# A transformer block on eight cores: the decay loop of its linear attention is overlapped by one step, and the background weight conversion is spread anew

## The chip, the cores and the metric

The kernel runs on the eight cores of one Trainium2 chip, one batch element to a core, with the same program on each and no exchange between them. The metric is the device time of the slowest core, in microseconds (us). A core has five engines that run their own instruction streams and meet at semaphores: TensorE (PE, matrix products into PSUM), VectorE (DVE), ScalarE (ACT), GpSimd (POOL, which also issues the DMAs that convert a type) and SyncE (SP, DMAs alone).

## The reference

The block computes, for x of 2048 tokens by 1024 per core:

```python
h = rms_norm(x, g1)
proj = h @ w_in          # gla q, k, v, output gate, two low-rank decays of 16, mla q, kv, rope
# group A: gated linear attention in both directions, 4 heads, dk 64, dv 128, chunks of 64
lg_f = log_sigmoid(g_lr_f @ gk_fwd_w + gk_fwd_b) / 16        # (S, 4*64); lg_b alike
b = cumsum(g within the chunk)                                # inclusive
q_rel = q * exp(b - b[mid]);  k_rel = k * exp(b[mid] - b)     # mid = 31
o = masked(q_rel k_rel^T) v + q exp(b) S;  S = exp(b_last) S + (k exp(b_last - b))^T v
# backward direction: the same on the flipped sequence, without the diagonal
gla = rms_norm(o_fwd + o_bwd) * silu(g_gate)
# group B: multi-head latent attention, 8 heads, softmax over all 2048 tokens
x = x + concat(gla, mla) @ w_out
x = x + hierarchical_moe(rms_norm(x, g2))   # 4 groups x 8 experts, top 1 then top 2
```

The 32 experts' weights come in float32 and are used in bfloat16.

## The kernel before

**Stages.** All compute engines leave a stage together (`stage_end`). The projection stage goes over 16 tiles of 128 tokens and leaves the normed input transposed in `hT`, keys and queries of the softmax attention in `khT` and `qhT`, and values. The second stage holds two parts, of which this change is in the first: the gate part (`pe_gate`, `act_gate`, `dve_gate`, `pool_gate`), then softmax attention with the linear attention's recurrence woven into it (`pe_att` and the others), 262 steps of one 128x1024 exponential. The third computes the output projection, adds x, routes; the last runs the experts.

**The decay loop.** It has eight steps `n = 2g + hp`: `g` is a group of 512 tokens, `hp` a half of the 256 channels. For each new `g`, PE computes the low-rank decays (eight products, 32 output partitions, into bank 0), which ACT copies to `lrT` (float32). Then for both directions `d_`:

- PE: z from `waug` and `lrT`, a float32 product, into bank 1 or 2 (L653); then the products of q (L658, bank 3 or 4) and k (L663, bank 5 or 6), eight each.
- ACT: `Gt = exp(-z + bias)` (L689), `Gt = ln(1 + Gt)` (L691), that is minus the log decay times 16.
- DVE: a scan `Ft` of it within chunks of 64 (`smask` is 0 at a chunk's first column; L723), copies of the chunk's last column into `end` (L725) and of its middle one into `mid` (L727, L731), and the difference to the middle (L728, L732). The backward direction first subtracts `Gt` again, to make the scan exclusive (L730).
- ACT: `Ep` and `Em`, the exponentials of plus and minus that difference (L699, L700), and `kS`, a copy of k (L704).
- DVE: `qr = q * Ep / 8` (L736, q from PSUM). POOL: `kr = kS * Em` (L758, both from SBUF).

In the order of each engine's stream, a step is finished before the next one begins; PE alone runs ahead as far as its banks go: it waits for `qr` of step n-2 before it fills a q bank. `Gt`, `Ft`, `Ep` and `Em` have one buffer a direction, `kS` has one in all. After the eight steps DVE makes `alp`, the decay from chunk to chunk (L739 to L743), ACT its exponential (L705), and PE and ACT compute the SiLU of the output gate in 16 tiles (L673, L707).

**The conversion.** `stage_w(j)` (L321), j from 0 to 191, issues one DMA from POOL's queue: 64 rows of 2048 of the experts' weights, from float32 in HBM to bfloat16 in HBM (`wbf`), 256 KB written. Where in POOL's stream each stands is written out by hand: three a tile in the projection (48), five a step of the decay loop (40), one every second SiLU tile (8), and in attention two every five steps (L1081, 96), each behind a wait on the score product of its step. The output stage reads `wbf`:

```python
e.wait_ge(s("d_wbf"), 96 * NE)      # L1113, SP, before its two early load_w
e.wait_ge(s("d_wbf"), 96 * NE)      # L1227, ACT, the first thing in act_out
```

## Time and profile before

| | |
|---|---|
| time, median of 3 runs | 1039.02 us (1038.48 to 1040.93) |
| the profiled execution | 1033.37 us, span of its slowest core (2) 1031.5 us |
| spans of the cores | 988.0 to 1031.5 us |
| busy share of the span | PE 72%, ACT 52%, PE weight loads 44%, DVE 43%, POOL 39% |
| mean granted TensorE clock | 0.87 of full speed |
| moved by DMA | 170.64 MB, mean 165 GB/s |

The profile is one execution; a page of it gives busy time per engine and forty slices of the span, and the trace behind it can be asked for stretches, waits and single instructions. Shares over the whole span are means over stages with different limits, so the stage of the change has to be looked at by itself. Core 2 has 200 instructions more than most others, of a tail for experts with many tokens, and is the slowest.

### The profile page before, as it was taken

The page shows a single profiled execution, that of the slowest core. Times are in us where ns is not written, and L with a number is a line of the kernel's source. Part 1 is how long each engine was busy: PE and PEld are TensorE (multiplying, and loading weights), DVE is VectorE, ACT ScalarE, POOL GpSimd, SP SyncE. Part 2 cuts the span into 40 slices and gives each one's busy share as a digit, 9 for nine tenths or more (in the row PEclk, how much of TensorE's full clock was granted, in tenths as well). Part 3 has the DMA queues.
Part 4 walks back from the last instruction along what each step waited for, and adds up shares of the span by engine and source line. Part 5 has one row for each costly group of instructions (what it writes and reads, how often), then busy time and mean ns, then how long its engine had stood idle before and what let it go on. Part 6 is the DMA issues. An engine that isn't in the chain of part 4 may idle for free.

```text
span 1031.5 us, 19516 instructions; the slowest of 8 cores (988.0 to 1031.5 us)
## 1 busy us (share of the span) xinstructions
PE 737.8 (72%) x6718; PEld 450.0 (44%) x6770; DVE 441.9 (43%) x988; ACT 541.4 (52%) x910; POOL 399.6 (39%) x586
## 2 busy tenths in 40 slices
PE   1677875787887999999989884961276775666651
PEld 0344443222344556665555542431255554554431
DVE  4477775667123445553545333676121212121211
ACT  3578874555376799996878732440132221222120
POOL 3175666345234434442343100027544244433450
PEclk9889897888998899997989997975598888898885
DMA  8699999999999999999999299887279999999973
GB/s 163 155 142 149 152 110 111 128 111 111 110 113 106 110 108 111 111 165 109 113 145 111 43 318 340 292 182 143 57 189 268 264 260 262 259 266 250 278 132 69
DMA packets 60998, 170.64 MB, mean 165 GB/s; under 512 B 15149, under 2 KB 15661, under 8 KB 60373
## 3 DMA queue, kind: packets, MB, share of 16 engines
q0 software_dynamic: 30368, 86.60, 62.2%
q1 hardware_dynamic: 27657, 74.93, 25.8%
q10 hardware_dynamic: 2880, 7.87, 2.4%
q8 instruction: 59, 0.97, 0.4%
q14 instruction: 34, 0.28, 0.1%
HBM read 202.66 MB, written 85.71 MB: 280 GB/s over the span
## 4 chain that ended last, share of the span: by engine, by line
PE 36%; DMA 23%; issue 11%; POOL 10%; DVE 8%; SPq 7%; ACT 3%; another core or an unknown queue 0%; ACTq 0%; POOLq 0%; DVEq 0%
PE pb L944 13%; SPq L1136 6%; PE pb L960 6%; DMA hs<-h_rows,LT 6%; DMA X<-x 4%; DMA out<-yq,LQ 3%; DMA wsl<-w_bf 3%; PE pb L673 2%; POOL qkf L593 2%; DMA out<-X 2%; PE pb L794 2%; DMA wkvb<-mla_w_kvb 1%; PE pb L1484 1%; POOL w_bf L321 1%; PE pb L840 1%
## 5 line engine op out<-in xcount | busy, mean ns | idle before, releaser
L984 ACT ACTIVATE pbuf<-pb 128x1024 bf16<-128x1024 f32 x256 | 253.4, 1022 | 38.6 <-PE pb L944 33.5
L944 PE MATMUL pb<-qhT,khT 96*128 96x512 bf16 x512 | 163.8, 403 | 3.6 <-ACT pbuf L984 2.0
L321 POOL DMA_DIRECT2D w_bf<-w_exp x192 | 99.0, 517 | 162.1 <-PE pb L944 133.3
L960 PEld LDWEIGHTS pb<-vo,pbuf 128*128 128x128 bf16 x2048 | 102.1, 101 | 79.1 <-issue 24.7
L1532 ACT ACTIVATE xT<-pb 128x1024 bf16<-128x1024 bf16 x32 | 32.7, 1023 | 190.7 <-PE pb L1461 190.7
L960 PE MATMUL pb<-vo,pbuf 128*128 128x65 bf16 x2048 | 110.2, 197 | 10.2 <-issue 9.5
L1387 POOL DMA_INDIRECT out<-yb,LT x32 | 51.1, 1596 | 124.8 <-DVE yb L1565 62.8
L1484 PE MATMUL pb<-xT,wsl 128*128 128x160 bf16 x1024 | 94.7, 254 | 1.4 <-DMA wsl<-w_bf 1.3
L1484 PEld LDWEIGHTS pb<-xT,wsl 128*128 128x128 bf16 x1024 | 85.8, 108 | 11.7 <-issue 5.8
L1565 DVE TENSOR_SCALAR yb<-pb,LT 128x512 f32<-128x512 f32 x32 | 24.0, 751 | 136.1 <-PE pb L1495 136.1
L1167 POOL DMA_INDIRECT lists<-ent,posA x32 | 32.4, 1012 | 105.3 <-DVE posA L1354 96.2
L1181 PE MATMUL pb<-wo,hT 128*128 128x512 bf16 x248 | 62.5, 410 | 1.7 <-DVEq L135 1.0
L1461 PE MATMUL pb<-ident,hs 128*128 128x128 bf16 x256 | 24.1, 249 | 50.4 <-DMA hs<-h_rows,LT 50.4
L1236 ACT ACTIVATE hb<-X 128x1024 bf16<-128x1024 f32 x16 | 16.9, 1057 | 64.8 <-DVE X L1264 59.2
L1461 PEld LDWEIGHTS pb<-ident,hs 128*128 128x128 bf16 x256 | 18.7, 112 | 61.0 <-issue 61.0
L1470 PE MATMUL pb<-ident,hq 128*128 128x128 bf16 x64 | 6.9, 274 | 52.8 <-DMA hq<-h_rows,LQ 52.8
L944 PEld LDWEIGHTS pb<-qhT,khT 96*128 96x128 bf16 x512 | 32.8, 100 | 23.3 <-issue 6.7
L1264 DVE TENSOR_TENSOR X<-X,pb 128x512 f32<-128x512 f32 x32 | 21.0, 683 | 49.3 <-DMA X<-x 40.1
L1181 PEld LDWEIGHTS pb<-wo,hT 128*128 128x128 bf16 x256 | 25.7, 104 | 33.1 <-issue 10.2
L758 POOL TENSOR_TENSOR kr<-kS,Em 128x512 bf16<-128x512 f32 x16 | 20.3, 1269 | 44.2 <-ACT kS L704 38.5
L1495 PE MATMUL pb<-wsl,hid 128*128 128x512 bf16 x104 | 34.5, 438 | 2.7 <-issue 1.9
L398 PE MATMUL pb<-wv,hT 128*128 128x512 bf16 x118 | 30.7, 394 | 7.2 <-DMA wkvb<-mla_w_kvb 6.7
(271 smaller groups left out, 1450.2 us busy)
## 6 DMA issues: line engine op xcount, KB each, us to landing
w_bf<-w_exp POOLq DMA_DIRECT2D x192, 256.0 KB
wsl<-w_bf SPq DMA_DIRECT2D x108, 384.0 KB, 20.5
xt<-x SPq DMA_DIRECT2D x16, 512.0 KB, 12.8
X<-x SPq DMA_DIRECT2D x16, 512.0 KB, 9.4
out<-X SPq DMA_DIRECT2D x16, 512.0 KB, 9.6
wsl<-w_bf ACTq DMA_DIRECT2D x20, 384.0 KB, 20.8
h_rows<-hb SPq DMA_DIRECT2D x16, 256.0 KB, 6.5
wo<-w_out POOLq DMA_DIRECT2D x1, 2048.0 KB
```

Of the source, the lines that this page charges most:

```text
L321: e.dma_start(out=wbf[r0:r0 + 64, c * 2048:(c + 1) * 2048], in_=bass.AP(wexp_d, r0 * 6144 + c * 2048, [[6144, 64], [1, 2048]])).then_inc(s ...
L944: ins = e.matmul(PA[n % 2][:, kt * 512:(kt + 1) * 512], lhsT=khT[0:96, h, k * 128:(k + 1) * 128], rhs=qhT[0:96, h, qb * 512:(qb + 1) * 512 ...
L960: ins = e.matmul(P[4 + par][:, q * 66:q * 66 + 65], lhsT=pbuf[m % 4][:, kt * 512 + q * 128:kt * 512 + (q + 1) * 128], rhs=vo[:, k, h, 0:65 ...
L984: e.activation(out=pbuf[n % 4][:, :], in_=PA[n % 2][:, :], func=AF.Exp, scale=scale)._wait_ge(s("p_s"), n + 1).then_inc(s("a_p"), 1)
L1136: e.dma_start(out=wsl[i % NRING][:, c * 1536:(c + 1) * 1536], in_=wbf[e_ * 128:(e_ + 1) * 128, c * 1536:(c + 1) * 1536]).then_inc(s("d_wsl ...
L1167: e.indirect_dma_start(out=lst[:, :], out_offset=bass.IndirectOffsetOnAxis(ap=posA[:, k, t:t + 1], axis=0), in_=ent[:, t, k, :], in_offset ...
L1181: ins = e.matmul(P[bk][:, :], lhsT=mixT[:, kc, tsl], rhs=wo[:, kc, ch * 512:(ch + 1) * 512], start=kc == 0, stop=kc == 7)
L1387: e.indirect_dma_start(out=out_d[:, :], out_offset=bass.IndirectOffsetOnAxis(ap=LT[:, ORDER[i], 0:1], axis=0), in_=yb[:, b, :], in_offset= ...
L1461: ins = e.transpose(out=pv[:, kc, :], in_=hsB[:, i % NHS, kc * 128:(kc + 1) * 128], identity=ident[:, :])
L1484: ins = e.matmul(P[2 + m][:, f * CAP:(f + 1) * CAP], lhsT=wv[:, kc, m * 256 + f * 128:m * 256 + (f + 1) * 128], rhs=xT[:, i % 8, kc, :], s ...
L1495: ins = e.matmul(P[4 + ch][:, :], lhsT=hid[i % 2][:, f * CAP:f * CAP + MAIN], rhs=wv[:, f, ch * 512:(ch + 1) * 512], start=f == 0, stop=f ...
L1532: e.activation(out=xT[:, i % 8, :, 0:MAIN], in_=Pb[tr_no(i) % 2][:, :].rearrange("p (c n) -> p c n", c=8), func=AF.Copy)._wait_ge(s("p_xtr ...
```

## The change

- The loop is one step deep: ACT computes Exp and Ln of step n, then Ep, Em, kS of step n-1; DVE scans and subtracts for step n and multiplies qr of step n-1 between. `Gt` gets two buffers a direction. PE computes the low-rank decays of the next group ahead of the products of a group's first step, and z of step n+1 behind the products of step n.
- z is a bfloat16 product over 128 partitions. `wlr` holds the 32 low-rank columns four times (one DVE copy in the projection, at tile step 8), so bank 0 gets the decays four times; `lrT` holds them rounded to bfloat16, and in its second quarter what the rounding lost (a new DVE subtract, `dve_lo`); `whl` holds the weights rounded in quarters 0, 1 and 3, less the exact ones in quarter 3 and zero in quarter 2 (three small loads, a memset, a subtract).
- The backward scan is exclusive by itself: `(state + Gt) * smask`, from column 1 on. The subtract of L730 goes, `end` of this direction becomes an add, and the difference is written to `Gt` in both directions.
- Of the 192 conversion DMAs, the decay loop issues 32, four a step, where it had 40, SiLU 8 as before, and attention 104, at four of every nine steps.

```diff
-        wlr = A("wlr", [128, 8, 32], BF16)
+        wlr = A("wlr", [128, 8, 128], BF16)
...
-        Gt = [A("Gt%d" % i, [128, 512], F32) for i in range(2)]
+        Gt = [[A("Gt%d_%d" % (u, d_), [128, 512], F32) for d_ in range(2)] for u in range(2)]
...
+                if i == 8:
+                    e.tensor_copy(out=wlr[:, :, 32:128].rearrange("p k (r c) -> p k r c", r=3),
+                                  in_=bcast_ap(wlr[:, 0, 0:32], [[128, 8], [0, 3], [1, 32]]))._wait_ge(s("d_wgla"), 32).then_inc(s("v_wlr"), 1)
...
+                    for r in (0, 32, 96):
+                        e.dma_start(out=whl[r:r + 32, :], in_=waug_d[:, :]).then_inc(s("d_whl"), 16)
...
+        def pe_lr(e, g):
+            if g:
+                e.wait_ge(s("v_lo"), g)
+            for kc in range(8):
+                ins = e.matmul(P[0][:, :], lhsT=wlr[:, kc, :], rhs=hT[:, kc, g * 512:(g + 1) * 512],
+                               start=kc == 0, stop=kc == 7)
+            ins.then_inc(s("p_lr"), 1)
+
+        def pe_z(e, n):
+            g, hp = divmod(n, 2)
+            e.wait_ge(s("v_lo"), g + 1)
+            for d_ in range(2):
+                if n:
+                    e.wait_ge(s("a_es"), 2 * (n - 1) + d_ + 1)
+                e.matmul(P[1 + d_][:, :], lhsT=whl[:, (d_ * 2 + hp) * 128:(d_ * 2 + hp + 1) * 128], rhs=lrT[g % 2][:, :], start=True,
+                         stop=True).then_inc(s("p_z"), 1)
...
+            pe_lr(e, 0)
+            e.wait_ge(s("v_whl"), 2)
+            pe_z(e, 0)
             for n in range(8):
...
-                    e.matmul(P[1 + d_][:, :], lhsT=waug[96:128, (d_ * 2 + hp) * 128:(d_ * 2 + hp + 1) * 128], rhs=lrT[g % 2][96:128, :], start=True,
-                             stop=True).then_inc(s("p_z"), 1)
+                if hp == 0 and g < 3:
+                    pe_lr(e, g + 1)
                 if n >= 2:
                     e.wait_ge(s("v_qr"), 2 * (n - 1))
...
+                if n < 7:
+                    pe_z(e, n + 1)
...
+        def act_decay(e, n):
+            g, hp = divmod(n, 2)
+            for d_ in range(2):
+                k = 2 * n + d_
+                src = Gt[n % 2][d_]
+                sgn = 1.0 if d_ else -1.0
+                if n:
+                    e.wait_ge(s("v_qr"), k - 1)
+                    e.wait_ge(s("g_kr"), k - 1)
+                e.activation(out=Ep[d_][:, :], in_=src[:, :], func=AF.Exp, scale=sgn / 16)._wait_ge(s("v_d"), k + 1).then_inc(s("a_e"), 1)
+                e.activation(out=Em[d_][:, :], in_=src[:, :], func=AF.Exp, scale=-sgn / 16).then_inc(s("a_e"), 1)
+                if d_ == 0:
+                    if n:
+                        e.wait_ge(s("g_kr"), 2 * n)
+                    e.activation(out=kS[:, :], in_=P[5 + hp][:, :], func=AF.Copy)._wait_ge(s("p_gq"), 2 * n + 2).then_inc(s("a_kS"), 1)
...
+            for n in range(9):
+                if n < 8:
...
+                        if n >= 2:
+                            e.wait_ge(s("a_e"), 4 * (n - 2) + 2 * d_ + 2)
...
+                    if hp == 0 and g < 3:
+                        act_lr(e, g + 1)
+                if n >= 1:
+                    act_decay(e, n - 1)
...
+        def dve_lo(e, g):
+            e.tensor_tensor(out=lrT[g % 2][32:64, :], in0=P[0][32:64, :], in1=lrT[g % 2][32:64, :], op=ALU.subtract)._wait_ge(s("a_lr"), g + 1).then_inc(s("v_lo"), 1)
...
-                        e.tensor_tensor(out=G[:, :], in0=F[:, :], in1=G[:, :], op=ALU.subtract).then_inc(s("v_scan"), 1)
-                        e.tensor_copy(out=mid[:, dh, g * 8:(g + 1) * 8], in_=Gv[:, :, 32])._wait_ge(s("v_scan"), 3 * n + 3).then_inc(s("v_end"), 1)
-                        e.tensor_tensor(out=Fv, in0=Gv, in1=per_chunk(G, 32), op=ALU.subtract)._wait_ge(s("v_end"), 4 * n + 3).then_inc(s("v_d"), 1)
...
+                            e.tensor_tensor_scan(out=F[:, 1:512], data0=G[:, 0:511], data1=smask[:, 1:512], initial=0.0, op0=ALU.add,
+                                                 op1=ALU.mult).then_inc(s("v_scan"), 1)
...
+                            e.tensor_tensor(out=end[:, dh, g * 8:(g + 1) * 8], in0=Fv[:, :, 63], in1=Gv[:, :, 63],
+                                            op=ALU.add).then_inc(s("v_end"), 1)
+                        e.tensor_copy(out=mid[:, dh, g * 8:(g + 1) * 8], in_=Fv[:, :, at]).then_inc(s("v_end"), 1)
+                        if d_:
+                            e.wait_ge(s("v_end"), 4 * n + 3)
+                        e.tensor_tensor(out=Gv, in0=Fv, in1=per_chunk(F, at), op=ALU.subtract).then_inc(s("v_d"), 1)
+                    if n >= 1:
+                        dve_qr(e, n - 1, d_)
+                if hp == 0 and g < 3:
+                    dve_lo(e, g + 1)
...
-                stage_w(e, 48 + 5 * n)
-                stage_w(e, 49 + 5 * n)
+                stage_w(e, 48 + 4 * n)
...
-                stage_w(e, 88 + i)
+                stage_w(e, 80 + i)
...
-                if n % 5 in (1, 3) and n // 5 < 48:
+                if n % 9 in (1, 3, 5, 7) and n // 9 < 26:
                     e.wait_ge(s("p_s"), n)
-                    stage_w(e, 96 + 2 * (n // 5) + n % 5 // 2)
+                    stage_w(e, 88 + 4 * (n // 9) + n % 9 // 2)
```

## Rows read from the trace of the kernel before

**Rows 1.** The page: the span, and the DMA engines' busy tenths in 40 slices.

```profile
span 1031.5 us, 19516 instructions; the slowest of 8 cores (988.0 to 1031.5 us)
...
DMA  8699999999999999999999299887279999999973
```

**Rows 2.** Windows: stretch, length, busy us of each engine, granted clock, DMA share, GB/s.

```profile
184.00:188.00 4.00, 4.00 (x13) 1.43 (x12) 3.93 (x7) 2.29 (x4) 0.00 (x0) 0.61 1.13 152
200.00:204.00 4.00, 3.81 (x6) 1.17 (x7) 0.90 (x1) 1.89 (x3) 2.61 (x5) 0.60 1.02 114
...
200.00:257.00 57.00, 45.93 (x133) 16.31 (x136) 37.71 (x62) 31.61 (x54) 27.43 (x40) 0.82 1.01 111
257.00:291.00 34.00, 29.42 (x127) 13.02 (x130) 5.24 (x9) 11.91 (x21) 7.96 (x13) 0.95 1.02 111
400.00:440.00 40.00, 39.99 (x537) 25.19 (x533) 22.86 (x52) 39.28 (x48) 15.73 (x26) 1.00 0.97 111
560.00:570.00 10.00, 8.73 (x114) 5.21 (x111) 5.59 (x13) 8.58 (x11) 3.88 (x6) 1.00 0.80 111
570.00:576.00 6.00, 6.00 (x84) 3.89 (x83) 1.86 (x5) 5.99 (x7) 0.50 (x1) 1.00 0.67 95
```

**Rows 3.** Timeline of DVE in the loop: start, us, instruction, idle before and releaser.

```profile
191.60 1.97 DVE L723 TENSOR_TENSOR_SCAN Ft<-smask,Gt 128x512 f32<-128x512 bf16 x1 [1.07 <-ACT Gt L691]
...
203.10 1.23 DVE L723 TENSOR_TENSOR_SCAN Ft<-smask,Gt 128x512 f32<-128x512 bf16 x1 [3.57 <-ACT Gt L691]
204.36 0.17 DVE L725 COPY end<-Ft 128x8 f32<-128x8 f32 x1
...
204.51 0.69 DVE L728 TENSOR_TENSOR Gt<-Ft 128x512 f32<-128x512 f32 x1
205.12 1.22 DVE L723 TENSOR_TENSOR_SCAN Ft<-smask,Gt 128x512 f32<-128x512 bf16 x1
...
207.85 0.68 DVE L736 SCALAR_TENSOR_TENSOR qr<-pb,Ep 128x512 bf16<-128x512 f32 x1
...
211.98 1.97 DVE L723 TENSOR_TENSOR_SCAN Ft<-smask,Gt 128x512 f32<-128x512 bf16 x1 [1.07 <-ACT Gt L691]
```

**Rows 4.** Timeline: POOL's last conversion issue, SP's first weight loads.

```profile
570.80 0.50 POOL L321 DMA_DIRECT2D w_bf<-w_exp  x1 [1.44 <-PE pb L944]
...
589.41 5.31 SPq L1136 DMA_DIRECT2D wsl<-w_bf  x8
```

**Rows 5.** Timeline of ACT in the loop.

```profile
210.09 0.62 ACT L700 ACTIVATE Em<-Ft 128x512 f32<-128x512 f32 x1
210.61 0.68 ACT L689 ACTIVATE Gt<-pb,zb 128x512 f32<-128x512 f32 x1
211.32 0.63 ACT L691 ACTIVATE Gt<-Gt 128x512 f32<-128x512 f32 x1
```

**Rows 6.** Timeline of PE in the loop.

```profile
177.38 3.31 PE L647 MATMUL pb<-hT,wlr 128*32 128x512 bf16 x8 [1.54 <-ACTq L135]
...
192.23 1.89 PE L663 MATMUL pb<-hT,wqk 128*128 128x512 bf16 x8
194.05 1.90 PE L647 MATMUL pb<-hT,wlr 128*32 128x512 bf16 x8
200.19 3.19 PE L653 MATMUL pb<-lrT,waug 32*128 32x512 f32 x4 [4.24 <-ACT lrT L683]
```

**Rows 7.** Timeline of POOL beside the scan of 191.60.

```profile
191.20 1.28 POOL L758 TENSOR_TENSOR kr<-kS,Em 128x512 bf16<-128x512 f32 x1
```

**Rows 8.** Timeline: the loop's last two qr, and the first SiLU.

```profile
259.20 1.46 DVE L736 SCALAR_TENSOR_TENSOR qr<-pb,Ep 128x512 bf16<-128x512 f32 x2
...
264.13 1.08 ACT L707 ACTIVATE hT<-pb 128x512 bf16<-128x512 f32 x2
```

**Rows 9.** DMA queue of POOL, windows 0 to 177 and 0 to 588: packets, MB, share.

```profile
q0 software_dynamic: 4437, 15.42, 72.3%
...
q0 software_dynamic: 18592, 57.23, 84.6%
```

More of the change, by code:

```diff
@@ L205, in build @@
         assert A.off <= SB_END - 64
-        lrT = [A("lrT%d" % i, [128, 512], F32, at=L0 + 2048 * i) for i in range(2)]
+        lrT = [A("lrT%d" % i, [128, 512], BF16) for i in range(2)]
+        assert A.off <= WHL
         waug = A("waug", [128, 512], F32, at=L0 + 4096)
-        assert A.off <= SB_END
+        whl = A("whl", [128, 512], BF16, at=WHL)
         A.reset(R0)
@@ L676, in act_gate @@
         def act_gate(e):
+            act_lr(e, 0)
             e.wait_ge(s("v_yy"), 3)
[L678 to L704 removed]
@@ new lines, in act_gate @@
+            for n in range(9):
+                if n < 8:
+                    g, hp = divmod(n, 2)
+                    for d_ in range(2):
+                        k = 2 * n + d_
+                        G = Gt[n % 2][d_]
+                        if n >= 2:
+                            e.wait_ge(s("a_e"), 4 * (n - 2) + 2 * d_ + 2)
+                        e.activation(out=G[:, :], in_=P[1 + d_][:, :], func=AF.Exp, scale=-1.0,
+                                     bias=zb[:, 4 + d_ * 2 + hp:5 + d_ * 2 + hp])._wait_ge(s("p_z"), k + 1).then_inc(s("a_es"), 1)
+                        e.activation(out=G[:, :], in_=G[:, :], func=AF.Ln, bias=1.0)._wait_ge(s("a_es"), k + 1).then_inc(s("a_g2"), 1)
+                    if hp == 0 and g < 3:
+                        act_lr(e, g + 1)
+                if n >= 1:
+                    act_decay(e, n - 1)
@@ L710, in dve_gate @@
         def dve_gate(e):
             e.tensor_scalar(out=zb[:, 4:8], in0=zb[:, 0:4], scalar1=-1.0, scalar2=None, op0=ALU.mult)._wait_ge(s("d_gate"), 32).then_inc(s("v_yy"), 1)
+            e.memset(Ft[1][:, 0:1], 0.0).then_inc(s("v_f0"), 1)
+            e.memset(whl[64:96, :], 0.0).then_inc(s("v_whl"), 1)
+            e.tensor_tensor(out=whl[96:128, :], in0=waug[96:128, :], in1=whl[96:128, :], op=ALU.subtract)._wait_ge(s("d_whl"), 48).then_inc(s("v_whl"), 1)
+            dve_lo(e, 0)
             e.wait_ge(s("g_set"), 3)
-            for n in range(8):
+            e.wait_ge(s("v_f0"), 1)
@@ L714, in dve_gate @@
+            for n in range(9):
                 g, hp = divmod(n, 2)
[L715 removed]
                 for d_ in range(2):
[L717 to L732 removed]
@@ L733, in dve_gate @@
-                for d_ in range(2):
-                    k = 2 * n + d_
-                    e.wait_ge(s("p_gq"), 2 * n + 1)
-                    e.scalar_tensor_tensor(out=qr[:, d_ * 2 + hp, gs_], in0=P[3 + hp][:, :], scalar=0.125, in1=Ep[d_][:, :],
-                                           op0=ALU.mult, op1=ALU.mult)._wait_ge(s("a_e"), 4 * n + 2 * d_ + 1).then_inc(s("v_qr"), 1)
+                    if n < 8:
+                        k = 2 * n + d_
+                        dh = d_ * 2 + hp
+                        G, F = Gt[n % 2][d_], Ft[d_]
+                        Gv, Fv = c64(G[:, :]), c64(F[:, :])
+                        at = 32 if d_ else 31
+                        e.wait_ge(s("a_g2"), k + 1)
+                        if d_ == 0:
+                            e.tensor_tensor_scan(out=F[:, :], data0=smask[:, :], data1=G[:, :], initial=0.0, op0=ALU.mult,
+                                                 op1=ALU.add).then_inc(s("v_scan"), 1)
+                        else:
+                            e.tensor_tensor_scan(out=F[:, 1:512], data0=G[:, 0:511], data1=smask[:, 1:512], initial=0.0, op0=ALU.add,
+                                                 op1=ALU.mult).then_inc(s("v_scan"), 1)
+                        e.wait_ge(s("v_scan"), k + 1)
+                        if d_ == 0:
+                            e.tensor_copy(out=end[:, dh, g * 8:(g + 1) * 8], in_=Fv[:, :, 63]).then_inc(s("v_end"), 1)
+                        else:
+                            e.tensor_tensor(out=end[:, dh, g * 8:(g + 1) * 8], in0=Fv[:, :, 63], in1=Gv[:, :, 63],
[4 more added lines that the diff above has]
+                        e.tensor_tensor(out=Gv, in0=Fv, in1=per_chunk(F, at), op=ALU.subtract).then_inc(s("v_d"), 1)
```

70 lines of the change are left out of this document (15 added, 55 removed).

## The prediction

> **What bounds the kernel now.** I read the page's slices first, then the stretches (windows), the order of time on each engine inside the gate stage, and last the DMA queue's bytes. The program is a chain of stages that all compute engines leave together, so a microsecond counts where a stage ends later for it. The stages on the slowest core are: projection to 177, gate loop 177 to 264, SiLU of the output gate to 291, attention to 589, then output and experts. The profiled execution took 1033.4 us; its span is 1031.5 [rows 1]; the median of the runs is 1039.0, 5.6 above it. I sum against the profiled one and carry the difference over.
>
> The gate loop is bound by no engine. In 200 to 257, PE is busy 45.9 of 57 us, DVE 37.7, ACT 31.6, POOL 27.4 [rows 2]. Its scans say why: the first scan of step 1 starts at 191.60, that of step 2 at 203.10 and that of step 3 at 211.98 [rows 3]: 20.4 us for two steps, 10.2 a step. Each step goes once round: product z on PE, Exp and Ln on ACT, scan and subtract on DVE, Exp on ACT, product qr on DVE, then the next.
>
> The second bound is hidden: DMA. The page's DMA row is 9 nearly everywhere up to slice 22 [rows 1]; the conversion of expert weights (192 pieces issued by POOL) runs at 110 to 111 GB/s whenever its share of the engines is near 1 [rows 2]. The last piece is issued at 570.80, and the engines are at 0.67 of their time in 570 to 576 [rows 4, 2]; so it ends near 576. The first operation of the output stage on ACT (L1227), and SP's two early loads (L1113), wait for all 192. SP starts those at 589.41 [rows 4], when attention is done: the conversion is 13 us ahead today.
>
> **The gate loop after: what a step costs.** Bodies overlap by one step, so I sum each engine alone.
>
> DVE: start to start, scan to end copy 1.26, end and mid copy to the subtract 0.15, subtract to the next scan 0.61 [rows 3]. The backward half becomes scan, end (now an add on 8 columns, taken as 0.09), mid, one subtract: the L730 subtract of 512 columns goes, and so does the wait of the mid copy on it. The exclusive scan is the same instruction with its operators exchanged and 511 columns; no row shows it, I take 1.22, as the inclusive one; half or twice that would be 1.2 a step either way. Each half is 2.02, two qr about 1.35 (one product of 512 columns from PSUM is 0.68 [rows 3]), the new subtract on the low part 0.68 every second step, taken at 0.3. Together 5.7 us.
>
> ACT: Em to Exp 0.52, Exp to Ln 0.71 [rows 5]; two Exp/Ln pairs 2.5, five others 2.6, the low-rank copy 0.3 (its 128 partitions cost no more than 32: its 512 columns are those of an Exp, 0.68). 5.4 us.
>
> PE: 8 products with 512 columns start within 1.82 us (192.23 to 194.05), cold some 0.41 each (3.31 for 8) [rows 6]. Sixteen are 3.6, and the two z, f32 today and 3.2 us cold [rows 6], become two bf16 products, 0.45; the low-rank ones 1.8 every second step, now 128 wide in place of 32 but of as many columns. 4.95 warm, 9.0 cold.
>
> POOL: two kr of 1.28 and four issues of 0.5: 4.6.
>
> DVE would set the step at 5.7, but for POOL. Where kr started at 191.20 and ran 1.28, the scan of 191.60 took 1.97 instead of 1.23, ending just after a full scan laid behind kr's end would [rows 3, 7]. Today such meetings are rare, since the engines take turns. In the new order kS and Em of the step before are ready at about the start of DVE's step, so kr(0) meets the first scan and delays what follows by 1.25; kr(1) comes while subtract and qr run, and qr reads PSUM and is not held up, so it costs about 0.65. I take **7.6 us a step**. Ends: 6.6 if kr hides under the qr as far as it can (DVE's SBUF work 4.05 plus two kr 2.55), 8.3 if neither hides.
>
> The Trainium skill (SBUF — State Buffer, SBUF: two separate sides) says that VectorE with two SBUF inputs and GpSimd reading SBUF hold one port pair in turn, each for its whole instruction. By that rule the sum without collisions, 5.7, can't be reached and 6.6 is the floor; the trace's 0.75 us longer scan agrees.
>
> Does PE keep up? It may start the products of step n only when DVE has ended step n-1 (the wait on v_qr), then 4.05 to z of n+1, then 1.5 for Exp and Ln: 5.6 warm, within 7.6. Its idle gap is 1.7 or 3.5 us by turns; after 4.2 idle us in before (the 200.19 row [rows 6]) the clock stood at 0.60 over 200 to 204 [rows 2], which is the lower level, 1.2 GHz, for most of it. Half a step's products at the lower level bring z 1.6 later, at 7.2, still covered; a whole step of them, 8.9, is not (rival B).
>
> **Start, end, sum.** After: low-rank product cold 3.3 from 177.4, copy 0.7, low part 0.7, z 0.9, the prefetched low-rank product cold 3.4, products of step 0 (two cold, then warm from about 187, as the 0.61 of 184 to 188 has it [rows 2]) 3.9, z, Exp, Ln 1.8: DVE starts step 1 at 192.1. Seven steps of 7.6, less 0.75 for low parts that they don't have: 244.5. The tail from the last two qr over the alp operations and the table load to the first SiLU is 4.9 (259.20 to 264.13 [rows 8]) and stays: its second Ep is ready while the first qr runs. SiLU starts at 249.4, against 264.13. That is **14.7 us**. The SiLU and attention stages have the same PE and ACT work. In the projection, one copy of 768 bf16 columns is new on DVE (0.7; bounded by 0, if it fills one of DVE's waits, and 1.3, as a scan), and three small loads. Net 14.0.
>
> **The conversion moves with it.** 32 pieces instead of 40 are issued in the loop, 8 in SiLU, 104 instead of 96 in attention, four in nine steps. A piece is 0.262 MB, 2.36 us at 111 GB/s. Before, 40 pieces in 87 us of loop (0.46 a us) kept the share at 1.01 [rows 2]; 32 in some 72 us (0.44) do so too, with a queue that was already behind, so DMA loses nothing there. Bytes to serve after 177 are as before, 41.8 MB [rows 9], so the conversion doesn't end 14 us earlier by itself. Before, the share was 0.97 in 400 to 440 and 0.80 and 0.67 at the end [rows 2]: 0.04 x 40 + 0.21 x 10 + 0.34 x 6 is 6 us of engines unused; other stretches of attention may hold as much again, so at a full share all of it would be done 0 (if rate, not share, is the limit) to 11 us earlier. The faster issue (one per 2.55 us in attention against 2.83) uses that slack. So the conversion ends at 565 to 576, I take 570. Attention ends at 589.4 - 14.0 = 575.4. The cover is 5 us where it was 13; past it, a faster gate stage gives nothing. The output stage, whose loads begin at this point, shifts whole.
>
> Forecast: 1033.4 - 14.0 = 1019.4 for the profiled kind, **1025 us** as median.
>
> **Rivals.**
> A. The conversion sets the end. If locks cost little (step 6.6, gate gain 14.7 + 7.0 = 21), attention would end at 568, and ACT's L1227 wait becomes the path. Gain 589.4 - 570 = 19 (13 to 25 by the bounds), perhaps more, as the first X tiles are already added when it opens: 1020. For it: the 110 GB/s that never varies. Against: kr meets the scans.
> B. PE's clock. The gaps return each step, the clock falls as at 200.19, and PE, with 44 products a pair of steps at 0.41, needs 9.0 a step. Gain 14.7 - 7 x 1.4 = 5: 1034. Against: the products behind a gap are full 128x128 work, and where PE ran such products it was at 1.00 in 400 to 440 [rows 2]. The Trainium skill (TensorE: Matmul & The Clock Gate, A second HAM failure mode: psum-queue depth-cycling) says that small idles between groups of products make the clock go to and fro and cost throughput; by it, this case is the outcome. The 0.82 of 200 to 257 agrees that it goes to and fro today.
> C. The queue gets too deep. Attention's 262 steps take 298 us, 1.14 each, so the last piece is issued at step 232, 276 + 264 = 540, and 30 us before its conversion ends: 12 pieces are queued, where before had 2 (570.80 to 576). If POOL must wait for room before an issue, its state products (L830) queue behind it, PE's state matmuls for them, and attention stretches: POOL 20 us late at step 232, of which the 30 steps left absorb half; gain 14 - 10 = 4 to 6: 1033. No row shows a full queue, nor an issue above some 0.5 us.
> D. Slower: DMA loses rate. Of the 41.8 MB some 3 are wg and wo; 38.6 MB of pieces at 111 GB/s is 348 us. If deeper queues or X loads among them push it to 105, that is 20 us more, the end is 570 + 20 = 590, and with L1227's wait the time is above before's. It decides at 106 GB/s over the whole; the 110 to 111 in three stretches [rows 2] speaks against it.
> E. No change: a wait I overlooked (kS has one buffer, and the Ep wait names kr and qr of the step before) keeps a step at 10.
>
> **How the numbers follow.** My forecast 0.52; A 0.18; B 0.14; C 0.05; D 0.05; E 0.06. Measurement tells 0.3%, 3 us, from no change. Faster is the forecast, A, most of B and C: 0.86; same E and the rest of B: 0.08; slower D and a little: 0.06. The forecast's own range is 1021 to 1031 (steps of 7.0 to 8.4). The range takes in A and most of B and C: 1016 to 1034.
>
> **What would show it.** SiLU's first activation near 249 and scans of like place 15.2 apart per two steps (A: 13.2; B: 18; E: 20). Scans or mid copies stretched beside kr. No wait of any length on ACT Gt by DVE; PE waiting for DVE's qr. The last piece landing before attention's end (forecast) or ACT idle at L1227 (A, D). POOL's issues at 0.5 us throughout (C: longer). Wrong altogether would be a longer attention, or an exclusive scan much dearer than 1.22.

## The result and the profile after

The changed kernel took 1045.95 us (median of 4 runs, 1044.89 to 1046.22), the kernel before 1038.75 beside it (1036.38 to 1040.93). The ratio is 1.006, 95% interval 1.0041 to 1.008: slower by 0.6%, where 1.3% faster was forecast. The profiled execution took 1044.89 us. Its slowest core is core 1; all rows below are of core 2, the core of the rows of before, unless another is named. Core 2 has a span of 1038.8 us, against 1031.5 [rows 1]. Executions of one program come in a faster and a slower kind: time ratios below use the faster alone, the profiles of loop_only, early4 and early4_late12_2 are of slower ones (in none of them does one die stand out), and the rows of sp_traffic and late12, where one die ran at a clock of 0.77 and 0.81, are means over the four cores of the other.

**The loop did what was forecast.** The timeline of DVE in the loop, changed kernel (columns as in [rows 3]):

```profile
189.03 1.23 DVE L768 TENSOR_TENSOR_SCAN Ft<-smask,Gt 128x512 f32<-128x512 bf16 x1 [0.52 <-ACT Gt L730]
...
191.84 1.21 DVE L771 TENSOR_TENSOR_SCAN Ft<-Gt,smask 128x511 f32<-128x511 f32 x1
193.16 0.99 DVE L777 TENSOR_TENSOR end<-Ft,Gt 128x8 f32<-128x8 f32 x1
194.06 0.16 DVE L779 COPY mid<-Ft 128x8 f32<-128x8 f32 x1
194.25 2.22 DVE L782 TENSOR_TENSOR Gt<-Ft 128x512 f32<-128x512 f32 x1
...
202.27 0.17 DVE L777 TENSOR_TENSOR end<-Ft,Gt 128x8 f32<-128x8 f32 x1
...
233.21 1.23 DVE L768 TENSOR_TENSOR_SCAN Ft<-smask,Gt 128x512 f32<-128x512 bf16 x1 [0.38 <-ACT Gt L730]
```

The first scan of step 1 is at 189.03 and that of step 7 at 233.21: six steps in 44.2 us, 7.4 each, where before had 10.2. The exclusive scan takes 1.21 in three of the eight steps, and 1.57 to 1.76 in the five where a `kr` had begun before it. Between the scans DVE hardly idles; what remains is work stretched beside `kr`: the add on 8 columns takes 0.99 in one place and 0.17 in another, one subtract 2.22 instead of 0.69. The first SiLU (L737) starts at 246.8, against 264.13 [rows 8]: 17.3 us won. On the eight cores it starts between 244.5 and 250.5.

**The attention gave it back.** One row for ACT's 256 exponentials, the kernel before and then the changed one (count, shortest/median/longest in ns, first and last start):

```profile
L984 ACT ACTIVATE pbuf<-pb x256: 1004/1023/1057, 292.8 to 587.7; 128x1024 bf16<-128x1024 f32 x128
```

```profile
L1032 ACT ACTIVATE pbuf<-pb x256: 1004/1023/1057, 273.8 to 589.4; 128x1024 bf16<-128x1024 f32 x128
```

The attention starts 19.0 us earlier and ends 1.7 later: 315.6 us instead of 294.9, with no exponential slower than before. Over the eight cores the mean length is 312.3 against 291.2, and it grew on each. Windows over exactly these stretches and over a common inner one (columns as in [rows 2]), before and then changed:

```profile
300.00:540.00 240.00, 221.96 (x2783) 137.63 (x2782) 115.22 (x295) 205.55 (x231) 97.29 (x155) 0.93 0.99 120
292.80:587.70 294.90, 273.32 (x3430) 169.70 (x3430) 138.87 (x348) 255.85 (x289) 111.72 (x178) 0.93 0.93 113
```

```profile
177.00:195.00 18.00, 14.87 (x62) 6.06 (x60) 12.05 (x21) 10.89 (x19) 4.66 (x9) 0.92 0.69 90
195.00:246.00 51.00, 33.93 (x130) 13.38 (x130) 47.98 (x70) 32.92 (x60) 36.63 (x46) 0.90 0.96 114
300.00:540.00 240.00, 217.18 (x2572) 132.51 (x2571) 107.21 (x267) 191.41 (x216) 91.92 (x147) 0.87 0.99 119
273.80:589.40 315.60, 289.34 (x3430) 176.78 (x3430) 138.43 (x348) 256.94 (x289) 116.15 (x186) 0.87 0.94 113
```

PE has the same 3430 matrix instructions, but a granted clock of 0.87 instead of 0.93, and ACT's idle time is larger. The last column says that DMA ran at 113 GB/s in both. What differs is how much was moved. The DMA totals of the same two stretches, before and then changed:

```profile
DMA packets 12389, 33.36 MB, mean 113 GB/s; under 512 B 4855, under 2 KB 5111, under 8 KB 12202
```

```profile
DMA packets 13079, 35.63 MB, mean 113 GB/s; under 512 B 4994, under 2 KB 5250, under 8 KB 12891
```

35.63 / 33.36 is 1.068, and 315.6 / 294.9 is 1.070. The 2.27 MB more are 20.1 us at 113 GB/s; the attention is 20.7 us longer. It starts earlier, at the same rate of transfer, so more of the conversion is left for it. With equal rates the two quotients must be alike, so they don't tell whether the bytes set the length or the length the bytes (the pieces are issued by attention steps). And the inner window shows that share and rate are not the whole: 0.99 and 119 to 120 GB/s in both, yet 2783 products before and 2572 after. What differs there is the depth of the queue. Counted as pieces issued less pieces landed, on the three cores of each trace where all landings can be told, 4.4 pieces were in flight on the mean of 300 to 540 us before and 7.4 after, with at most 9 and 12. Part of the transfer time was also lost at the start of the loop: from 177 to 195 the DMA engines are busy 0.69 of the time, where before had 1.02 at the same place, because POOL issues nothing from 178.06 to 194.07; it waits 13.3 us for `kS` of step 0, and the step's pieces stand behind its `kr`.

**Where PE loses the time.** The chief waits of the attention (total us, times, longest), changed kernel and then before:

```profile
ACT pbuf L1032 <- PE pb L992: 55.6, 63, 5.4
...
PEld pb L1008 <- issue: 44.7, 104, 4.9
...
PE pb L1008 <- issue: 16.6, 9, 4.8
```

```profile
ACT pbuf L984 <- PE pb L944: 33.5, 40, 2.6
PEld pb L960 <- issue: 24.1, 53, 2.4
...
PE pb L960 <- issue: 9.5, 6, 2.3
```

ACT waits 22.1 us more for the score product, and PE waits for nobody: "issue" is time for which the profile shows no semaphore. One such place in the changed kernel:

```profile
303.67 0.22 PE L1008 MATMUL pb<-vo,pbuf 128*128 128x65 bf16 x2
...
308.66 0.49 PE L1008 MATMUL pb<-vo,pbuf 128*128 128x65 bf16 x6 [4.76 <-issue]
308.66 0.32 PEld L1008 LDWEIGHTS pb<-vo,pbuf 128*128 128x128 bf16 x5 [4.86 <-issue]
```

Eight products of one group stand in the stream with no wait between them; PE stops after the second for 4.8 us. The DMA queues from 304 to 308 us of that core:

```profile
q0 software_dynamic: 66, 0.22, 65.9%
q1 hardware_dynamic: 5, 0.20, 29.1%
q8 instruction: 1, 0.02, 3.3%
```

The queue named "instruction" carries 59 packets of 16 KB in the whole run; one lies in this window and none in the 4 us on either side. In the attention of the changed kernel there are 63 gaps of PE of 1.2 us or more on the eight cores, and 62 have such a packet inside or less than 0.5 us before; before it is 40 of 44. At 62 of the 63 and 35 of the 44 the profile shows no semaphore, and each of these has a packet beside it. Such a packet comes every 10.4 us on a core, so at random some 4 in 10 would coincide (an estimate). After such gaps the clock stands at the lower level: 72 us a core in the changed attention (mean of the cores), 41 before.

Behind the attention core 2 loses another 5.6 us (-19.0 + 20.7 + 5.6 = 7.3, the difference of the spans).

### The profile page after: what moved, and what is told of

It is laid out like the page before. It is cut to its first block, busy times and chain, and to the rows that moved or that the text cites. A ratio compares the mean times of both kernels' runs of the same rounds, so it can differ in the third digit from the quotient of the medians.

```text
span 1043.3 us, 19308 instructions; the slowest of 8 cores (998.0 to 1043.3 us)
## 1 busy us (share of the span) xinstructions
PE 748.0 (72%) x6710; PEld 454.9 (44%) x6710; DVE 434.9 (42%) x948; ACT 538.4 (52%) x908; POOL 400.0 (38%) x583
## 4 chain that ended last, share of the span: by engine, by line
PE 34%; SPq 18%; issue 14%; DMA 13%; POOL 8%; DVE 7%; ACT 3%; another core or an unknown queue 2%; DVEq 0%; POOLq 0%; ACTq 0%
SPq L1184 17%; PE pb L992 13%; PE pb L1008 6%; DMA out<-X 3%; DMA wsl<-w_bf 3%; DMA X<-x 2%; PE pb L693 2%; POOL qkf L598 2%; PE pb L842 2%; DMA wkvb<-mla_w_kvb 2%; POOL w_bf L323 2%; PE pb L888 1%; DMA g<-norm_gain 1%; POOL rgB L598 1%
## 5 line engine op out<-in xcount | busy, mean ns | idle before, releaser
L992 PE MATMUL pb<-qhT,khT 96*128 96x512 bf16 x512 | 178.8, 435 | 6.9 <-issue 4.1
L1008 PEld LDWEIGHTS pb<-vo,pbuf 128*128 128x128 bf16 x2048 | 111.1, 106 | 88.2 <-issue 42.1
L1008 PE MATMUL pb<-vo,pbuf 128*128 128x65 bf16 x2048 | 118.6, 205 | 6.9 <-issue 6.3
L1580 ACT ACTIVATE xT<-pb 128x1024 bf16<-128x1024 bf16 x32 | 32.8, 1024 | 171.6 <-PE pb L1509 85.3
L1229 PE MATMUL pb<-wo,hT 128*128 128x512 bf16 x256 | 66.7, 422 | 0.8 <-DVEq L135 0.8
L992 PEld LDWEIGHTS pb<-qhT,khT 96*128 96x128 bf16 x512 | 34.0, 102 | 26.7 <-issue 12.8
L1543 PE MATMUL pb<-wsl,hid 128*128 128x512 bf16 x128 | 38.9, 433 | 0.7 <-DVE hid L1633 0.7
L1597 ACT ACTIVATE sil<-pb 128x320 f32<-128x320 f32 x32 | 14.0, 437 | 41.2 <-PE pb L1532 33.5
L1418 POOL DMA_INDIRECT hs<-h_rows,LT x32 | 31.5, 984 | 8.6 <-issue 8.4
```

The lines of the kernel that those rows point to most:

```text
L992: ins = e.matmul(PA[n % 2][:, kt * 512:(kt + 1) * 512], lhsT=khT[0:96, h, k * 128:(k + 1) * 128], rhs=qhT[0:96, h, qb * 512:(qb + 1) * 512 ...
L1008: ins = e.matmul(P[4 + par][:, q * 66:q * 66 + 65], lhsT=pbuf[m % 4][:, kt * 512 + q * 128:kt * 512 + (q + 1) * 128], rhs=vo[:, k, h, 0:65 ...
L1229: ins = e.matmul(P[bk][:, :], lhsT=mixT[:, kc, tsl], rhs=wo[:, kc, ch * 512:(ch + 1) * 512], start=kc == 0, stop=kc == 7)
L1543: ins = e.matmul(P[4 + ch][:, :], lhsT=hid[i % 2][:, f * CAP:f * CAP + MAIN], rhs=wv[:, f, ch * 512:(ch + 1) * 512], start=f == 0, stop=f ...
L1580: e.activation(out=xT[:, i % 8, :, 0:MAIN], in_=Pb[tr_no(i) % 2][:, :].rearrange("p (c n) -> p c n", c=8), func=AF.Copy)._wait_ge(s("p_xtr ...
```

## The experiments

The theory, from here on the load theory: the conversion must move the same bytes in less time; full DMA engines make PE's instruction fetches late, PE stops, its clock falls, and the attention lengthens until the bytes fit. The expectations also call it theory Q, the fetch theory or the busy-engines theory. The first rival is the new pattern of issues (four in nine steps), the second the depth of POOL's own queue. "Attention" is the mean over eight cores from the first to the last start of the exponentials in the profiled run, "gaps" PE's stops of 1.2 us or more in it, "no wait" those of them for which the profile shows no semaphore, "low" the time at the lower clock. The time ratio is to the kernel before on the same chip; chips differ (before: 1037.6 to 1054.4 us), so ratios and not times are compared.

| kernel | pieces in attention | attention us | gaps, us a core | no wait | low us | ratio [95%] |
|---|---|---|---|---|---|---|
| before | 96 | 291.2 | 11.6 | 9.4 | 41 | |
| changed | 104 | 312.3 | 16.8 | 16.6 | 72 | 1.006 [1.0041, 1.008] |
| loop_only | 96 | 312.1 | 18.5 | 15.7 | 73 | 1.0105 [0.9965, 1.0246] |
| split_only | 104 | 297.9 | 11.7 | 10.7 | 50 | 1.015 [0.9998, 1.0303] |
| after_noconv | 0 | 264.1 | 0.8 | 0.8 | 8 | 0.9683 [0.9556, 0.9809] |
| before_noconv | 0 | 261.3 | 0 | 0 | 3 | 0.9834 [0.9706, 0.9962] |
| after_half | 52 | 272.4 | 4.8 | 4.5 | 18 | 0.9657 [0.9583, 0.973] |
| sp_traffic | 0, other copies | 327.2 | 30.2 | 30.2 | 88 | 1.0128 [1.0054, 1.0202] |
| after_depth4 | 104 | 329.8 | 45.5 | 4.9 | 76 | 1.012 [0.9997, 1.0242] |
| after_depth2 | 104 | 354.1 | 69.3 | 0 | 94 | 1.0398 [1.032, 1.0476] |
| late12 | 92 | 300.8 | 16.6 | 16.3 | 54 | 1.0123 [1.0048, 1.0199] |
| late12_2 | 92 | 298.7 | 15.9 | 15.2 | 51 | 1.0045 [0.9981, 1.0109] |
| early4_late12 | 88 | 293.0 | 14.4 | 14.2 | 46 | 0.9906 [0.9829, 0.9982] |
| early4_late12_2 | 88 | 292.3 | 12.7 | 12.3 | 43 | 0.9955 [0.9885, 1.0024] |
| late24 | 80 | 289.3 | 12.4 | 12.2 | 41 | 1.0179 [1.0041, 1.0318] |
| before_late12 | 84 | 290.3 | 12.8 | 11.3 | 39 | 1.0094 [1.0041, 1.0147] |
| early4 | 100 | 322.1 | 27.8 | 15.5 | 83 | 1.0041 [0.9993, 1.0088] |
| early8 | 96 | 323.3 | 32.1 | 16.5 | 78 | 1.0046 [1.0002, 1.0089] |
| after_again | 104 | 311.9 | 19.1 | 19.1 | 65 | 1.007 [1.0019, 1.0121] |
| before_again | 96 | 301.3 | 17.3 | 14.4 | 54 | 1.0023 [0.9976, 1.0071] |

Each attention is one profile. Two profiles of the kernel before have 291.2 and 301.3 us, two of the changed kernel 312.3 and 311.9, so a difference of 10 us between two single profiles shows little.

**The two halves of the change.** loop_only is the changed kernel with the old split of the pieces, split_only the kernel before with the new one.

```diff
 loop_only
-                if n % 9 in (1, 3, 5, 7) and n // 9 < 26:
+                if n % 5 in (1, 3) and n // 5 < 48:
 split_only
-                if n % 5 in (1, 3) and n // 5 < 48:
+                if n % 9 in (1, 3, 5, 7) and n // 9 < 26:
```

> The new loop with the conversion split of before (five pieces a step in the loop, two every five attention steps). Theory Q (the DMA queue is now never empty in attention, instruction fetches of PE come late behind it, PE stalls and drops to 1.2 GHz): the same bytes in the same time, so attention stays 310 to 318 us long on core 2 against 295 before, time 1040 to 1048. Theory P (the new pacing, four of nine steps, falls on the wrong steps of the recurrence and disturbs PE): attention back to 295, time 1020 to 1024.

> The old loop with the new split (four a step, 104 in attention at four of nine steps). Theory Q: the queue is a little fuller at the start of attention is not so, it is emptier by what the loop no longer issues, but is filled faster later; attention 0 to 8 us longer than 295, time 1038 to 1047. Theory P: attention as long as in the changed kernel, 312 to 318, time 1055 to 1060.

The times are too scattered to tell. The profiles tell: the new loop alone has the whole stretch (312.1), with 96 pieces in the old pattern; the new pattern with the old loop has 297.9, between the two profiles of before. The pattern is not the cause. On core 2 the two are 318.4 and 292.9 us, near the load theory's figures and far from theory P's.

**No conversion in the attention.** The attention's pieces are left out; the experts then reuse 14 experts' weights (after_noconv; before_noconv likewise), or, in after_half, 52 of 104 pieces are left out and 23 experts' weights serve all.

```diff
-                if n % 9 in (1, 3, 5, 7) and n // 9 < 26:
-                    e.wait_ge(s("p_s"), n)
-                    stage_w(e, 88 + 4 * (n // 9) + n % 9 // 2)
...
-            e_ = ORDER[i]
+            e_ = ORDER[i % 14]
```

> The changed kernel without the 104 conversion pieces of attention (so 18 experts get other experts' weights; the bytes loaded later are the same). Theory Q: no PE gaps of 2 to 5 us except at the start, attention 272 to 282 us, time 1005 to 1012. If attention is lengthened by something in the new loop (buffers, order, entry clock), it stays above 300.

> The kernel before without the 96 pieces of attention (17 experts get other weights). Theory Q: attention 272 to 282 us, as in the changed kernel so cut, time 1020 to 1028, and the difference of the two so cut is the 17 us of the loop. If the queue doesn't matter for PE, attention stays at 295.

> The changed kernel with half of the attention pieces, 52 in place of 104, at two of nine steps (nine experts get the weights of others). The queue then has 2.36 us of work every 5 us and empties between. Both forms of the fetch theory: 0 or 1 gap a core, attention 262 to 270 us, not halfway between 264 (none) and 312 (all). If each piece costs PE something by itself: about 288.

Both attentions shrink to 261 to 264 us, below the 272 to 282 expected, and the loop's gain comes out: 991.6 against 1007.1 us on one chip (two runs each), 15.5 us. The inner window of after_noconv, beside those of 300 to 540 above:

```profile
300.00:540.00 240.00, 236.44 (x3172) 149.24 (x3170) 129.85 (x317) 233.44 (x267) 59.92 (x72) 1.00 0.12 26
```

```profile
ACT pbuf L1032 <- PE pb L992: 7.8, 17, 1.3
PEld pb L1008 <- issue: 5.2, 15, 1.5
```

With the DMA engines at 0.12, PE does 3172 products at a clock of 1.00 where the changed kernel did 2572 at 0.87, and ACT's waits fall from 55.6 us to 7.8. The instruction packets are as many (30 against 30 on core 2), but only 3 gaps are left on the eight cores. Half the pieces cost 8 us, the other half 40: the cost sets in as the queue fills. With half of them it held 1.2 pieces on the mean of 300 to 540 us, and the stops that are left in after_half began with three to five in flight.

**Other copies in place of the conversion.** sp_traffic leaves the attention's pieces out and has SP copy 384 KB of float32 within HBM at the same steps, 104 times.

```diff
+                if n % 9 in (1, 3, 5, 7):
+                    jw = 4 * (n // 9) + n % 9 // 2
+                    e.wait_ge(s("p_s"), n)
+                    e.dma_start(out=scr[jw * 64:(jw + 1) * 64, :],
+                                in_=bass.AP(wexp_d, jw % 64 * 64 * 6144, [[6144, 64], [1, 1536]])).then_inc(s("d_scr"), 16)
```

> The changed kernel without the attention pieces; in their place SP issues at the same steps 104 plain float32 copies from HBM to HBM of 64 rows of 1536 (384 KB read and 384 KB written, against 512 and 256). If busy DMA engines make the fetches late whoever issues: gaps and a longer attention come back, 290 us or more. If it is POOL's queue or POOL's own time: attention stays at 264 to 270.

The attention is at 327 us, with 62 of 63 gaps beside an instruction packet. Neither POOL's issuing nor the change of type is the cause: transfers that SP issues do it too. Their queue was deep as well, 5 to 6 copies in flight on the mean of 300 to 540 us on the two cores where they can be counted, so this run doesn't part busy engines from a deep queue.

**A shallow queue.** POOL issues a piece only when the fourth (after_depth4) or the second (after_depth2) before it has landed.

```diff
+                    if jw >= 4:
+                        e.wait_ge(s(sem), 16 * (had + jw // 4))
                     stage_w(e, jw + 88, sem)
```

> The same with at most four queued. Depth theory: between, 3 to 5 gaps, attention 290 to 305. Busy-engines theory: as the changed kernel, 308 to 316.

> The changed kernel; in attention POOL issues a conversion piece only when the one two before it has landed, so at most two are queued. If it is the depth of the queue that makes fetches late: PE gaps above 1.2 us go from 8 to 2 or fewer a core, attention 280 to 295 us (the conversion's own rate then sets its end at 570 or so), time 1015 to 1025. If it is that the engines are busy at all: gaps as now, 8, attention 305 or more, since POOL's own waits come on top, time 1040 or more.

Slower the shallower: both theories miss, the depth theory on the length and the busy-engines theory on the stops. The wait is paid on POOL, and what stands behind it in its stream is late (after_depth4, core 2, the last line of it and the one of after_depth2 to be read beside the 44.7 above):

```profile
POOL w_bf L323 <- DMA w_bf<-w_exp: 70.9, 15, 13.0
ACT pbuf L1032 <- PE pb L992: 70.3, 43, 10.7
...
DVE Tf L863 <- POOL Sf L878: 29.9, 11, 11.5
...
PEld pb L1008 <- issue: 20.6, 55, 2.4
```

```profile
PEld pb L1008 <- issue: 16.9, 62, 0.3
```

PE waits for the states that POOL makes, and this makes up all of the 69.3 us of gaps of after_depth2 and 40.6 of the 45.5 of after_depth4. It tells against pacing by landings. But the stops without a wait, which the theory is about, go away with the depth: 62 on the eight cores of the changed kernel (16.6 us a core), 19 where four pieces may be in flight (4.9 us), none where two may. The DMA share of the attention falls too, from 0.95 to 0.86 and 0.70 (means of the cores), but share alone doesn't order the kernels: late24 has the engines busy for 0.79 and 12.2 us of such stops a core, with up to eight pieces in flight. In all the kernels with pieces in the attention, on the cores whose landings can all be told, no such stop began with fewer than three pieces in flight. So the depth of the queue, and not busy engines by themselves, goes with the stops. No run changes the depth with all else equal, so that it causes them is not shown strictly.

**Fewer pieces in the attention.** late12 issues the last 12 pieces in the output stage and 92 evenly in the attention (`ATT_N`); late24 24 and 80; before_late12 does it to the kernel before; early4_late12 also issues four more at the first projection tile.

```diff
+                if t == 0:
+                    for j_ in range(4):
+                        stage_w(e, j_)
...
-                if n % 9 in (1, 3, 5, 7) and n // 9 < 26:
+                if n in ATT_N:
...
+            e.wait_ge(s("v_h2"), 14)
+            for j in range(180, 192):
+                stage_w(e, j, "d_wbl")
```

> The changed loop; the last 12 pieces (experts 31 and 32 of the order) are issued in the output stage, after the 14th row store, where the DMA share of before falls to 0.55 and 0.02; attention issues 92 pieces, evenly over steps 1 to 234. Fetch theory: the response to load is steep near saturation (52 pieces 272 us, 104 pieces 312), so 92 give about 290 to 298; the end moves 14 to 22 us earlier, time 10 to 20 us below the kernel before. If load acts in proportion (264 + 0.46 a piece): attention 306, gain 3 to 6 us.

> The same, and four pieces more at tile 0 of the projection, where the DMA share is 0.67, so 88 in attention. Fetch theory: attention 283 to 292, 5 to 8 us below late12; the projection may end up to 2 us later, since these pieces go beside the first weight loads.

> 24 pieces late, 80 in attention. Fetch theory: attention 278 to 286 us; the 57 us of late pieces outlast the idle time of DMA (about 33 us), so the first gathers and expert loads wait and the stage behind is 5 to 20 us longer; time about as late12.

> The loop before with 12 late pieces, 84 in attention. Fetch theory: attention 272 to 278 against 291; time 8 to 15 us below before. Against late12 it tells what the new loop is worth once DMA has room: late12 should be 5 to 12 us faster than this.

The attention shortens with each piece less in the new loop (312, 301, 293, 289), but less than expected: late12 was to have 290 to 298 us, early4_late12 283 to 292, late24 278 to 286. The 12 pieces of late12 are 28 us of transfer and shortened it by 11.5, so the attention does not last as long as its bytes take. before_late12, expected at 272 to 278, has 290.3, as long as the shorter of the two profiles of before. And the output stage pays: from its last norm activation to the first expert the mean over the cores is 59.7 us in the changed kernel and 82.8 in late12. Only early4_late12 came out below the kernel before. before_late12 was to be 8 to 15 us below it and came out 0.9% above; late12 was to beat before_late12 by 5 to 12 us and does not (1.0123 and 1.0094), so with late pieces the new loop's gain does not show in the time.

**Early issue alone, and the pair again.** early4 and early8 issue four and eight pieces at the first tile, spread the other 100 and 96 of the attention evenly, and issue none late. Beside them ran the two kernels themselves, and on another chip the earlier pair again.

> The changed kernel with four conversion pieces more issued at the first projection tile, before 60 us, where the DMA engines have idle time (share 0.5 to 0.6 between 40 and 60 us), and so 100 instead of 104 in the attention; none is issued late. Theory (the attention is stretched by what keeps the DMA engines busy beside TensorE's instruction fetches): 4 pieces less of 104 are a little less load; the kernels with 92, 88 and 84 in it took 301, 293 and 290 us against 312, so the attention takes 305 to 309 us and the time is 0.3 to 1% below that of the changed kernel. Rival (only what is issued late in the output stage helped early4_late12): attention 311 to 314 us and the time of the changed kernel within 0.3%.

> Eight pieces early, 96 in the attention. Before 60 us some 10 us of idle time of the DMA engines are left, which are 4 to 5 pieces of 2.4 us; the rest would only make the queue deeper, and the engines stay as busy in the attention. Theory: the attention is within 3 us of that of early4, the time within 0.3% of it, or up to 0.5% longer where the early pieces hold back loads of the projections. Rival (the number of pieces issued in the attention decides, wherever the rest lie): attention 297 to 301 us, as with 92, and a time 1% below the changed kernel.

> The changed kernel itself, as the yardstick on this chip. Attention 308 to 316 us on the mean of the cores; 0.4 to 0.8% slower than the kernel before.

> The kernel before itself, with a profile on this chip. Attention 288 to 295 us on the mean of the cores; ratio 1.000 within its interval.

> The kernel of early4_late12 again, which came out at 0.9906 of the kernel before. On the last chip early4, early8, the changed kernel and the kernel before had attentions of 322, 323, 312 and 301 us, so pieces issued early took no load off. If the load on the DMA engines during the attention decides, its 88 pieces give an attention 15 to 22 us shorter than the changed kernel's 312, of which the output stage gives back some; the ratio is 0.985 to 1.000. Rival (the first result was chance of the chip): ratio 1.004 to 1.012 as for late12 and the changed kernel.

> The kernel of late12 again beside it. It differs by the four pieces issued early alone. If those are worth nothing, as early4 and early8 say, both have the same time within 0.3%; if they decide, this one is 1.5 to 2.5% longer, as the first pair had it (ratios 1.0123 and 0.9906).

The changed kernel came out as expected (311.9 us, ratio 1.007); the kernel before had 301.3 us, outside its 288 to 295. The theory's 305 to 309 us for early4 was missed by 13 us, its rival's 311 to 314 too, and early8's rival (297 to 301) as well. The times of early4, early8 and the changed kernel don't differ beyond their intervals. The timeline of POOL on its core 3 shows a mechanism that I had not expected here:

```profile
523.04 0.55 POOL L323 DMA_DIRECT2D w_bf<-w_exp  x1
523.59 0.93 POOL L1139 DMA_DIRECT2D wr<-w_router_group  x1
552.08 0.89 POOL L1140 DMA_DIRECT2D wr<-w_router_expert  x1 [27.57 <-issue]
```

```profile
POOL wr L1140 <- issue: 27.6, 1, 27.6
...
DVE Tf L867 <- POOL Sf L882: 18.4, 2, 18.1
...
PE pb L892 <- DVE Tf L867: 17.1, 1, 17.1
```

POOL stops for 27.6 us before it can issue the second of two small loads (64 KB in 1024 rows), its state products are late, and PE stands 17.1 us. Six of eight cores of early4 have this (PE 9.8 to 19.3 us, 11.6 on the mean of eight). All eight of early8 have a stop of 14.1 to 27.7 us after the two small loads, before a conversion piece (PE 7.3 to 20.8, mean 15.2). In the changed kernel POOL waits 7.0 to 7.6 us before a piece on three cores, between 510 and 524 us. What fills up there is open. It is not the number of pieces alone: by the bytes yet to land (an estimate), at 520 us the six cores of early4 had some 4 to 7 pieces in the queue and the other two some 2 and 4, but one core of after_again issued both small loads with 11 and 12 in flight and no stop. Without the stops of PE the attentions of early4 and early8 would be 310.5 and 308.1 (an estimate), 1 to 4 us below the changed kernel's, which is within what two profiles of a kernel differ. The second pair confirms the sign: early4_late12_2 is 0.9% below late12_2, between the 0.3% and the 1.5 to 2.5% of the two expectations, and was 2.1% below in the first pair, and both of its ratios to the kernel before are under 1, the second with an interval that reaches to 1.0024. Why four early pieces gain beside twelve late ones and nothing alone is open.

## Why the prediction was wrong

- *The step of the loop, "7.6 us a step"*: right, 7.4. Beyond the 5.7 of the engine alone the locks cost 1.7 where 1.9 was taken, though not where I put them: the first scan was never held (1.21 to 1.23 throughout), the exclusive scan was in five steps of eight (1.57 to 1.76 in place of 1.21), and so were operations on 8 columns. From the start of the `end` add to the next copy it is 0.09 as taken, and 0.90 to 0.92 beside `kr`. The scan of 191.60 [rows 3] ended at 193.57, 0.14 before, and not just after, a full scan behind `kr`'s end at 192.48. The low side of 6.6 was not reached; the Trainium skill (SBUF — State Buffer, SBUF: two separate sides) has VectorE and GpSimd take turns at one port pair for a whole instruction, and an add on 8 columns held 0.8 us longer agrees.
- *"SiLU starts at 249.4"*: 246.8. Step 1 began 3.1 us earlier than summed, since the clock stood at 1.00 from 180 us on (0.61 in 184 to 188 before [rows 2]) and the prefetched low-rank products took 1.9 us where 3.4 was summed; the gain was 17.3 where 14.7 was summed.
- *Rival B*: not seen. The clock of 177 to 246 is 0.90 to 0.92, above the 0.82 of before, and PE waits for DVE's `qr` (14.5 us, 6 times), as forecast.
- *"DMA loses nothing there"*: missed. It lost 5.6 us of its engines (0.31 of 18 us) where POOL waited for `kS` of step 0.
- *"The SiLU and attention stages have the same PE and ACT work"*, from which I took 589.4 - 14.0 = 575.4: **this is the step that failed.** The work is the same; the time is not. It measured 20.7 us more on core 2 and 21.1 on the mean of the cores. I costed the conversion only as an end time ("the cover is 5 us where it was 13") and not as transfers beside which PE runs slower, and I gave the deeper queue no effect on PE except by way of POOL (rival C). In the runs it went with stops of PE itself: 9.4 us a core before, 16.6 after, none with two pieces in flight. The rows were there: in before, the clock in attention stood at 1.00 in 400 to 440, where the share was 0.97 [rows 2], and I never asked why it was lower elsewhere (the queue was at its shallowest there, some 3 pieces on the three cores counted) or what the attention would take without the transfers (261.3, 30 us less).
- *"The conversion ends at 565 to 576"*: the last piece was issued at 565.7, the engines are idle from about 582. That is late by 6, but still ahead of the attention's end, so rival A has no place. Rival D, a lost rate, is not seen either: 113 GB/s in both. The kernel was slower without it, which no rival of mine had as its mechanism.
- *Rival C, POOL blocked by a deep queue*: its premise came out, 12 pieces forecast and up to 12 counted. POOL does stop without a semaphore, 7 us on three cores of the changed kernel and up to 30 in early4. It does not appear as a longer issue, as I forecast, but as idle time ahead of one, and that the queue's depth is what stops POOL is not shown. It is not the main cause: loop_only has no such wait above 3.9 us and the same attention.
- *The wrong outcome named at the end*, "a longer attention", is what came.

Shown by experiments: the transfers beside the attention lengthen it (no pieces 264, half 272, all 312; other copies 327), the new loop alone makes this worse, and it is worth some 15 us without them. Shown by counts in the traces: the stops of PE go with the number of transfers in flight, at equal share and rate. Argued from coincidence in time, not shown by a run of its own: that it is the late fetch of instructions that stops PE. The load theory's end, an attention as long as its bytes take, did not hold (late12). Not tested: whether it is the core's own queue or the memory that all eight cores load which delays. Open: the 5.6 us behind the attention. loop_only has that stretch as long as the kernel before (424.2 and 423.2 us on the mean of the cores), the changed kernel 429.6, after_again 441.4 beside 432.2 of before_again.

## What to carry to other kernels

Where a background transfer keeps the DMA engines full, don't carry the length of the compute stage beside it over unchanged: time won ahead of that stage leaves it more bytes and a deeper queue, and can come back in it whole. Before summing a gain, ask what the stage takes without the transfers (a kernel that leaves them out tells), and count transfers issued less transfers landed; share and rate can be the same while the queue grows. Pacing by waiting for landings costs more than it saves where compute stands behind the wait on that engine.

## What the runs showed of the hardware

- PE stops of 1.2 to 6.7 us in the middle of a group without a wait in the changed kernel (up to 11.2 in split_only), 62 of 63 beside a packet of the instruction queue. The profile puts them down to "issue". None was counted that began with fewer than three conversion pieces in flight; there were 62 on eight cores in the changed kernel, 19 with four allowed in flight, none with two, and 3 with no pieces issued in the attention.
- With full engines (share 0.95 or more) a core moved 104 to 112 GB/s between 300 and 380 us in every kernel that converts there, whatever the pattern of issues.
- POOL can stand 21 to 30 us without a semaphore before an issue (six cores of early4), while other issues of the same loads with up to 12 pieces in flight do not wait (after_again).
- An operation of DVE on 8 columns takes 0.17 us, and 0.98 to 1.13 beside a GpSimd product on SBUF; a scan of 511 columns 1.21, and 1.57 to 1.76.
